# Streaming encoder step on eight cores: token scale taken at the PSUM exit, unsplit fp32 gates in row tiles, full-width short convolution, another order of loads and work

## The chip, the cores and the metric

The kernel runs on the 8 NeuronCores of one Trainium2 chip, one program on all of them. A core has TensorE (matrix products into PSUM), VectorE, ScalarE and GpSimd, and SyncE, whose queue issues nearly all transfers from HBM to SBUF here. The engines run their own streams in order and meet through semaphores. The metric is the device time in microseconds of the slowest core; the profile shows one execution on the slowest core.

## What is computed

One layer of a hybrid encoder in fp32. The input (16 meta tokens, 1024 prompt tokens, and 32 sample tokens with old states) is normalised, projected to five groups of 1024 channels, and goes through an RG-LRU branch and a Conformer branch:

```python
xn = rms_norm(x, pre_g)
u = jnp.einsum('btd,de->bte', xn, w_in)
xr, gr, cv_v, cv_g, gc = jnp.split(u, [...], axis=-1)
xr, rg_buf_new = causal_dwconv(xr, rg_buf, rg_cw, rg_cb)         # width 4
r = sigmoid(xr_heads @ w_a + b_a)                                # 16 heads of 64
i = sigmoid(xr_heads @ w_x + b_x)
log_a = -RG_C * r * softplus(-lam); a = exp(log_a)
bx = sqrt(-expm1(2.0 * log_a)) * (i * xr)
h[t] = a[t] * h[t-1] + bx[t]                                     # over all tokens
y_r = h * silu(gr)
v, cv_buf_new = causal_dwconv(cv_v * sigmoid(cv_g), cv_buf, cv_cw, cv_cb)   # width 31
v = silu(layer_norm(v, cv_lg, cv_lb))
y_c = (v @ cv_w2 + cv_b2) * silu(gc)
y = concat([y_r, y_c]) @ w_out
return x + rms_norm(y, post_g), ...
```

`rms_norm(x, g)` is `x * rsqrt(mean(x*x) + eps) * g`. Its first part is one number per token, the token scale; `g` is one number per channel.

## The kernel before, in words

Channels lie on the partitions (8 blocks of 128, index `c` or `m`), tokens along the free dimension. Each core owns W = 136 tokens. The recurrence needs every earlier token, so each core runs the whole RG-LRU x path over L = 1044 tokens, in NCH = 3 chunks of 348, and everything else over its own tokens alone (166 with the halo of the width-31 convolution, or 136).

The x path is the accurate and costly part. `xh` and `xl` are the normalised input split into a rounded part and the rest (type fp32r), `wh` and `wl` the same for the weights of one block, and `x_chunk(c, i)` multiplies `wh*xh + wh*xl + wl*xh`: 24 matmuls of 348 columns (L339 to L341). ScalarE evicts each chunk twice: to `rg_in`, and to `rg_x` with the first tap of the short convolution (`x_evict`, L574 and L578). VectorE adds the other three taps chunk by chunk (`short_conv`, L973). The result is again split (`rg_high` on ScalarE, L587; `rg_low` on VectorE, L882, output `rg_xl`), the two gate matrices too (`gate_high`, `gate_low`), as block-diagonal 128x128 matrices of two heads, and `gate_chunk(c, i)` makes six matmuls of 348 columns for both gates (L353 to L355).

ScalarE then takes tanh of both gates of a chunk (`gate_tanh`, L597 and L599, into `ra` and `rd`), and once all three chunks of a block are there, `decay` over 1044 tokens (tanh L610, exp L613, square L619), and `root` (L623, with another function table). VectorE does `ix` (L979), `q` (L985), `cut`, `scan` (`b` product L991, scan L1001) and `y_product`.

The own tokens are served by items: ("g", m) and ("v", m) are gate and value of block m of the width-31 convolution, ("gr", m) and ("gc", m) the two SiLU gates. An item is 8 fp32 matmuls (L317) into one of two PSUM banks, read by ScalarE (`in_item`) and joined by VectorE (`glu`). The width-31 convolution is 32 VectorE operations per block (`conv_ops(n)` issues the next n, L943), strewn between other work.

The head: `own` (the own tokens) gives `xn`; for the streamed tokens each chunk is squared (`squares`, L530), summed on TensorE, its root taken, inverted on VectorE (L855), and `part = raw * g * rs` is made (L862), rounded to `xh` (L543) and the rest `xl` (L851). SyncE's queue loads `own`, the chunks, `par` (parameters), weight pairs into a ring of four (`load_pair`, 1 MB each), the x weights (`load_xw`) and the gate weights.

The order on every engine is written out by hand. In step c (2 to 7) TensorE does

```python
x_chunk(c, 0); gate_chunk(c - 1, 2); first item
x_chunk(c, 1); gate_chunk(c, 0);     second item
x_chunk(c, 2); gate_chunk(c, 1);     third item
```

so gate chunks follow the taps of single chunks. The tail is the last gates, `wor` items (output projection of y_r), LayerNorm, `w2` items, `woc` items and the output norm.

## Time and profile before

| | us |
|---|---|
| median of 3 runs (lowest to highest) | 317.92 (311.8 to 318.21) |
| the profiled execution | 312.03 |
| its span, first to last instruction, slowest core | 310.2 |
| spans of the 8 cores | 305.9 to 310.2 |
| VectorE busy / ScalarE busy | 239.4 / 179.9 |
| TensorE busy (matmuls overlap) | 266.1 |

The span begins with the first instruction of the core and ends with its last; 1.8 us of the execution lie around it. Busy time is the union of an engine's instructions. The granted clock of TensorE has a mean of 0.933 on this core, where 1.0 is 2.4 GHz and 0.5 is 1.2 GHz.

### The profile page before, as it was taken

What the parts mean: (1) busy time and instruction counts of PE and PEld (TensorE: products, weight loads), DVE (VectorE), ACT (ScalarE), POOL (GpSimd) and SP (SyncE); (2) the same over time, 40 slices, a digit from 0 to 9 for tenths busy, and PEclk for the clock granted to TensorE, in tenths of its full rate; (3) what the DMA queues carried; (4) which work ended last, traced back from release to release, by engine and by line L of the source; (5) the groups of instructions that cost most, each with busy time, mean ns of one, the idle gap of its engine ahead of it and who ended that gap; (6) DMA issues with size and microseconds to landing.
All of it is one profiled execution on the core that took longest, in us unless ns stands there. A gap on an engine that the chain in (4) does not pass through costs nothing.

```text
span 310.2 us, 4717 instructions; the slowest of 8 cores (305.9 to 310.2 us)
## 1 busy us (share of the span) xinstructions
PE 266.1 (86%) x1734; PEld 256.5 (83%) x1734; DVE 239.4 (77%) x586; ACT 179.9 (58%) x319; POOL 14.4 (5%) x24
## 2 busy tenths in 40 slices
PE   5894778989999299889889879799799799999991
PEld 5784667979999199779779779699699799999990
DVE  1574989999997995999999999989978979121004
ACT  1809596736659558388478578569459484700121
POOL 0000001000000200200200200300000100000000
PEclk9796895999999759999999999989989979999997
DMA  6999880840060330007260005103034435889801
GB/s 154 282 305 315 236 271 1 241 167 2 14 258 2 132 138 0 2 1 273 41 230 2 0 1 193 79 0 138 0 128 146 135 106 176 278 257 284 280 2 72
DMA packets 12918, 41.44 MB, mean 134 GB/s; under 512 B 4064, under 2 KB 8288, under 8 KB 8800
## 3 DMA queue, kind: packets, MB, share of 16 engines
q1 hardware_dynamic: 12608, 41.13, 40.8%
q8 instruction: 14, 0.23, 0.3%
q14 instruction: 8, 0.07, 0.1%
q10 hardware_dynamic: 288, 0.01, 0.1%
...
## 4 chain that ended last, share of the span: by engine, by line
DVE 49%; PE 31%; ACT 9%; DMA 4%; SPq 3%; issue 3%; DVEq 0%
PE ps L317 17%; DVE rg_x L973 9%; DVE conv L943 6%; DVE rb L1001 5%; DVE odd L943 5%; DMA raw<-x_stream 4%; DVE rc L991 3%; PE ps L341 2%; PE ps L339 2%; PE ps L340 2%; DVE xl L851 2%; DVE rg_xl L882 2%; SPq L263 2%; DVE part L862 2%; DVE wl L874 2%
## 5 line engine op out<-in xcount | busy, mean ns | idle before, releaser
L317 PE MATMUL ps<-xn,ring 128*128 128x136 f32 (+1 forms) x512 | 79.3, 314 | 4.1 <-ACT th L510 4.1
L317 PEld LDWEIGHTS ps<-xn,ring 128*128 128x128 f32 x512 | 77.5, 210 | 5.2 <-ACT th L510 4.3
L339 PE MATMUL ps<-xh,wh 128*128 128x348 f32 x192 | 64.0, 334 | 2.9 <-DVE wl L874 1.7
L340 PE MATMUL ps<-xl,wh 128*128 128x348 f32 x192 | 61.7, 321 | 0.0
L341 PE MATMUL ps<-xh,wl 128*128 128x348 f32 x192 | 61.6, 321 | 0.0
L973 DVE SCALAR_TENSOR_TENSOR rg_x<-rg_in,par,rg_x 128x348 f32<-128x348 f32 x72 | 41.5, 577 | 2.8 <-ACT rg_x L578 2.8
L943 DVE SCALAR_TENSOR_TENSOR conv<-vin,par,conv 128x136 f32<-128x136 f32 x120 | 42.8, 356 | 0.0
L943 DVE SCALAR_TENSOR_TENSOR odd<-vin,par,odd 128x136 f32<-128x136 f32 x112 | 40.1, 358 | 0.1
L339 PEld LDWEIGHTS ps<-xh,wh 128*128 128x128 f32 x192 | 36.2, 189 | 4.0 <-DVE wl L874 2.0
L353 PE MATMUL ps<-rg_xh,gate_h 128*128 128x348 f32 x48 | 18.1, 378 | 22.3 <-DVE rg_xl L882 21.8
L340 PEld LDWEIGHTS ps<-xl,wh 128*128 128x128 f32 x192 | 36.2, 189 | 0.0
L341 PEld LDWEIGHTS ps<-xh,wl 128*128 128x128 f32 x192 | 36.1, 188 | 0.0
L353 PEld LDWEIGHTS ps<-rg_xh,gate_h 128*128 128x128 f32 x48 | 9.6, 201 | 26.1 <-DVE rg_xl L882 24.9
L587 ACT ACTIVATE rg_xh<-rg_x 128x348 fp32r<-128x348 f32 x24 | 11.9, 498 | 21.0 <-DVE rg_x L973 21.0
L597 ACT ACTIVATE ra<-ps,par 128x348 f32<-128x348 f32 x24 | 13.3, 552 | 15.1 <-PE ps L355 15.0
L761 ACT ACTIVATE o_sq<-ps 128x136 f32<-128x136 f32 x8 | 2.3, 291 | 29.9 <-PE ps L317 29.9
L574 ACT ACTIVATE rg_in<-ps 128x348 f32<-128x348 f32 x24 | 10.9, 455 | 14.5 <-PE ps L341 12.8
L1001 DVE TENSOR_TENSOR_SCAN rb<-ra,rc 128x1040 f32<-128x1040 f32 x8 | 18.6, 2321 | 0.0
L355 PE MATMUL ps<-rg_xh,gate_l 128*128 128x348 f32 x48 | 16.7, 349 | 0.0
L851 DVE TENSOR_TENSOR xl<-part,xh 128x348 fp32r<-128x348 f32 x24 | 12.0, 520 | 5.9 <-ACT xh L543 5.9
L354 PE MATMUL ps<-rg_xl,gate_h 128*128 128x348 f32 x48 | 16.6, 346 | 0.0
L543 ACT ACTIVATE xh<-part 128x348 fp32r<-128x348 f32 x24 | 11.3, 493 | 7.8 <-DVE part L862 7.7
...
## 6 DMA issues: line engine op xcount, KB each, us to landing
...
gate_w<-gate SPq DMA_DIRECT2D x2, 256.0 KB, 15.6
...
```

The source lines that it names most:

```text
L317: mm = pe.matmul(out, ring[:, p % N_RING, h, k], rhs(k), start=start and k == 0, stop=stop and k == KT - 1, skip_group_check=shared)
L339: pe.matmul(out, wh[:, b, k], xh[:, k, cols(j)], start=k == 0, stop=False)
L340: pe.matmul(out, wh[:, b, k], xl[:, k, cols(j)], start=False, stop=False)
L341: mm = pe.matmul(out, wl[:, b, k], xh[:, k, cols(j)], start=False, stop=k == KT - 1)
L353: pe.matmul(out, gate_h[:, c % 2, m], rg_xh[:, n % 2], start=True, stop=False)
L354: pe.matmul(out, gate_h[:, c % 2, m], rg_xl[:, n % 2], start=False, stop=False)
L355: mm = pe.matmul(out, gate_l[:, c % 2, m], rg_xh[:, n % 2], start=False, stop=True)
L597: A(ra[:, c % 2, cols(j)], ps[:, GATE_BANK[0], 0:CH], ACT.Tanh, scale=0.5, bias=par[:, c, Q_BA:Q_BA + 1]).then_inc(gates_read, 1)
L851: TT(xl[:, k, cols(j)], part[:, (i * KT + k) % N_PART], xh[:, k, cols(j)], ALU.subtract)\
L943: STT(out=out, in0=src, scalar=w, in1=out, op0=ALU.mult, op1=ALU.add).then_inc(cv_taps, 1)
L973: STT(out=x, in0=rg_in[:, j * CH + k:j * CH + k + CH], scalar=par[:, c, P_RW + k:P_RW + k + 1], in1=x, op0=ALU.mult, op1=ALU.add).then_inc ...
L1001: dve.tensor_tensor_scan(rb[:, SCAN0:L], ra[:, c % 2, SCAN0:L], rc[:, SCAN0:L], 0.0, ALU.mult, ALU.add)\
```

## The change

1. `xh` and `xl` are made from `raw * g` alone, without the token scale. `chunk_high` reads `raw` on ScalarE with `g` as its scale, `chunk_low` makes `raw * g - xh` in one VectorE operation; `part` goes. The inverse mean square goes to a row `rs` of all 1044 tokens (`rs_inverted`, three reciprocals straight from PSUM), and one square root over it. `x_evict` is now one VectorE operation per block: three PSUM banks times `rs`, to `rg_in`.
2. ScalarE's `tap(c)` makes the first tap over 1044 tokens from `rg_in`; VectorE's `short_tap(c, k)` the other three, over 1044 tokens each.
3. The gates are plain fp32: `gate_chunk` takes `gate_w` and `rg_x` as they are, 64 rows (one head) at a time, in two halves of 174 columns; the output of one head has both gates, 64 partitions each, so that `gate_tanh` is four instructions on 64 partitions. The splits of both operands go.
4. Loads, items and all engines' orders are rewritten. A step c now begins with the items of `GAPS[c]`, then gate chunks of block c alternate with x chunks of block c + 1. The squares of all three chunks go through one path.

```diff
             sp.dma_start(own[:, :, :], x_own).then_inc(own_loaded, 16)
-            load_chunk(0)
             sp.dma_start(par[:, :, 0:PAR], par_in).then_inc(par_loaded, 16)
             load_pair(0)
+            load_pair(1)
+            load_chunk(0)
+            load_xw(0)
+            load_pair(2)
             load_chunk(1)
-            load_pair(1)
-            load_xw(0)
             load_chunk(2)
-            load_pair(2)
+            load_pair(3)
...
             def gate_chunk(c, i):
...
-                pe.wait_ge(rg_lo, n + 1)
-                pe.wait_ge(gw_lo, 2 * c + 2)
...
+                if i == 0:
+                    pe.wait_ge(rtaps, RPAD * (c + 1))
                 if n > 0:
-                    pe.wait_ge(gates_read, 2 * n)
-                for m in range(2):
-                    out = ps[:, GATE_BANK[m], 0:CH]
-                    pe.matmul(out, gate_h[:, c % 2, m], rg_xh[:, n % 2], start=True, stop=False)
-                    pe.matmul(out, gate_h[:, c % 2, m], rg_xl[:, n % 2], start=False, stop=False)
-                    mm = pe.matmul(out, gate_l[:, c % 2, m], rg_xh[:, n % 2], start=False, stop=True)
+                    pe.wait_ge(gates_read, 4 * n)
+                for t in range(2):
+                    for head in range(2):
+                        r = slice(64 * head, 64 * head + 64)
+                        mm = pe.matmul(ps[:, GATE_BANK[head], t * HCH:(t + 1) * HCH], gate_w[r, c],
+                                       rg_x[r, c % 2, i * CH + t * HCH:i * CH + (t + 1) * HCH], start=True, stop=True)
                 mm.then_inc(gates, 1)
...
+            for c in range(KT - 1):
+                for item in GAPS[c]:
                     in_item(item)
+                for i in range(NCH):
+                    gate_chunk(c, i)
+                    x_chunk(c + 1, i)
...
+                for head in range(2):
+                    r = slice(64 * head, 64 * head + 64)
+                    A(ra[r, c % 2, cols(i)], ps[0:64, GATE_BANK[head], 0:CH], ACT.Tanh, scale=0.5,
+                      bias=par[r, c, Q_BA:Q_BA + 1]).then_inc(gates_read, 1)
+                    A(rd[r, cols(i)], ps[64:P, GATE_BANK[head], 0:CH], ACT.Tanh, scale=0.5,
+                      bias=par[r, c, Q_BX:Q_BX + 1]).then_inc(gates_read, 1)
...
+            def x_evict(c):
...
+                TT(chunks(rg_in[:, RPAD:RPAD + L]), ps[:, 0:NCH, 0:CH], chunks(rs[:, :]), ALU.mult)\
+                    .then_inc(x_read, 1)
...
+            for c in range(KT):
+                x_evict(c)
+                set_x(c)
+                if c > 0:
+                    b_product(c - 1)
...
+                short_tap(c, 2)
+                if c > 0:
+                    set_b(c - 1)
+                conv_ops(1)
+                short_tap(c, 1)
+                conv_ops(1)
+                short_tap(c, 0)
+                if c > 0:
+                    scan(c - 1)
+                    conv_ops(1)
+                    y_product(c - 1)
+                step_glus(c)
+                if c + 2 < KT:
+                    weight_low(c + 2)
+                if c < KT - 1:
+                    conv_ops(18)
+                    ix(c)
+                    conv_ops(8)
+                    q(c)
+                    cut(c)
+                    conv_ops(4)
```

VectorE where a block's taps are made, in the middle of the program. Before, for the last chunk of a block (L958 `set_x`, L973 a tap, L991 `b` product, L996 `set_b`, L1001 scan):

```order
L958 TENSOR_TENSOR rg_in<-rg_in,par 128x3
L943 SCALAR_TENSOR_TENSOR odd<-vin,par,odd 128x136
L973 SCALAR_TENSOR_TENSOR rg_x<-rg_in,par,rg_x 128x348
L943 SCALAR_TENSOR_TENSOR conv<-vin,par,conv 128x136
L973 SCALAR_TENSOR_TENSOR rg_x<-rg_in,par,rg_x 128x348
L943 SCALAR_TENSOR_TENSOR odd<-vin,par,odd 128x136
L973 SCALAR_TENSOR_TENSOR rg_x<-rg_in,par,rg_x 128x348
L991 TENSOR_TENSOR rc<-rc,rg_x 128x1044
L943 SCALAR_TENSOR_TENSOR conv<-vin,par,conv 128x136
L996 SCALAR_TENSOR_TENSOR rc<-rc,keep,par 128x1
L943 SCALAR_TENSOR_TENSOR odd<-vin,par,odd 128x136
L1001 SCALAR_TENSOR_TENSOR rb<-ra,rc 128x1040
```

Now, for a whole block (L698 `x_evict`, L705 `set_x`, L738 `b_product`, L713 a tap, L744 `set_b`, L750 the scan, L756 `y_product`):

```order
L698 TENSOR_TENSOR rg_in<-ps,rs 128x1044
L705 TENSOR_TENSOR rg_in<-rg_in,par 128x3
L738 TENSOR_TENSOR rc<-rc,rg_x 128x1044
L713 SCALAR_TENSOR_TENSOR rg_x<-rg_in,par,rg_x 128x1044
L744 SCALAR_TENSOR_TENSOR rc<-rc,keep,par 128x1
L678 SCALAR_TENSOR_TENSOR conv<-vin,par,conv 128x136
L713 SCALAR_TENSOR_TENSOR rg_x<-rg_in,par,rg_x 128x1044
L678 SCALAR_TENSOR_TENSOR odd<-vin,par,odd 128x136
L713 SCALAR_TENSOR_TENSOR rg_x<-rg_in,par,rg_x 128x1044
L750 SCALAR_TENSOR_TENSOR rb<-ra,rc 128x1040
L678 SCALAR_TENSOR_TENSOR conv<-vin,par,conv 128x136
L756 TENSOR_TENSOR sgr<-rb,sgr 128x136
```

What were chunks of 348 is one eviction and three taps of 1044, and the `b` product stands ahead of the taps, the scan behind them.

TensorE where a block's gates begin. Before (L353 to L355 a gate chunk, L317 an item, L339 to L341 an x chunk):

```order
L339 MATMUL ps<-xh,wh 128x348
L340 MATMUL ps<-xl,wh 128x348
L341 MATMUL ps<-xh,wl 128x348
L353 MATMUL ps<-rg_xh,gate_h 128x348
L354 MATMUL ps<-rg_xl,gate_h 128x348
L355 MATMUL ps<-rg_xh,gate_l 128x348
L353 MATMUL ps<-rg_xh,gate_h 128x348
L354 MATMUL ps<-rg_xl,gate_h 128x348
L355 MATMUL ps<-rg_xh,gate_l 128x348
L317 MATMUL ps<-xn,ring 128x166 x8
L339 MATMUL ps<-xh,wh 128x348
L340 MATMUL ps<-xl,wh 128x348
```

Now (L278 three items, L317 a gate chunk, L299 to L301 an x chunk of the next block):

```order
L278 MATMUL ps<-xn,ring 128x166 x16
L278 MATMUL ps<-xn,ring 128x136 x8
L317 MATMUL ps<-rg_x,gate_w 128x174 x4
L299 MATMUL ps<-xh,wh 128x348
L300 MATMUL ps<-xl,wh 128x348
L301 MATMUL ps<-xh,wl 128x348
```

The three items of a step stand together ahead of its first gate chunk, and gate chunks have four short matmuls in place of six.

ScalarE around a block's decay. Before (L610, L613 and L619 are `decay`, L574 and L578 evictions, L597 and L599 gate tanhs, L587 `rg_high`, L623 `root`):

```order
L610 ACTIVATE rb<-ra,par 128x1044
L613 ACTIVATE ra<-ra,par 128x1044
L574 ACTIVATE rg_in<-ps 128x348
L578 ACTIVATE rg_x<-ps,par 128x348
L619 ACTIVATE rc<-ra 128x1044
L597 ACTIVATE ra<-ps,par 128x348
L599 ACTIVATE rd<-ps,par 128x348
L587 ACTIVATE rg_xh<-rg_x 128x348
L513 ACTIVATE th<-ps 128x136
L514 ACTIVATE vh<-ps 128x136
L732 ACT_TABLE_LOAD
L623 ACTIVATE rc<-rc 128x1044
```

Now (L484 and L486 the gate tanhs of the last chunk, L496 to L502 `decay`, L507 `root`, L471 `tap`, L438 the first item):

```order
L484 ACTIVATE ra<-ps,par 64x348
L486 ACTIVATE rd<-ps,par 64x348
L496 ACTIVATE rb<-ra,par 128x1044
L499 ACTIVATE ra<-ra,par 128x1044
L502 ACTIVATE rc<-ra 128x1044
L505 ACT_TABLE_LOAD
L507 ACTIVATE rc<-rc 128x1044
L562 ACT_TABLE_LOAD
L471 ACTIVATE rg_x<-rg_in,par 128x1044
L438 ACTIVATE th<-ps 128x166
```

Evictions and gate tanhs of other chunks no longer stand between the parts of `decay`, and the first tap and the items come after `root`.

## Rows read from the trace of the kernel before

**Rows 1.** The page: busy time of engines, and GB/s in 40 slices.

```profile
PE 266.1 (86%) x1734; PEld 256.5 (83%) x1734; DVE 239.4 (77%) x586; ACT 179.9 (58%) x319; POOL 14.4 (5%) x24
...
DVE  1574989999997995999999999989978979121004
...
GB/s 154 282 305 315 236 271 1 241 167 2 14 258 2 132 138 0 2 1 273 41 230 2 0 1 193 79 0 138 0 128 146 135 106 176 278 257 284 280 2 72
```

**Rows 2.** Timeline of TensorE: start, length, line, tiles, shape, count.

```profile
111.08 3.83 PE L317 MATMUL ps<-xn,ring 128*128 128x136 f32 x16
...
115.27 0.32 PE L339 MATMUL ps<-xh,wh 128*128 128x348 f32 x1
...
115.74 0.32 PE L339 MATMUL ps<-xh,wh 128*128 128x348 f32 x1
...
152.48 2.42 PE L317 MATMUL ps<-xn,ring 128*128 128x166 f32 x16
```

**Rows 3.** Windows: a steady step and the tail, busy time of each engine.

```profile
core 5: us, PE busy (x) PEld busy (x) DVE busy (x) ACT busy (x) POOL busy (x), PEclk, DMA share, GB/s
175.50:199.60 24.10, 20.81 (x138) 20.24 (x138) 23.30 (x62) 16.91 (x29) 2.02 (x4) 1.00 0.24 88
269.40:303.00 33.60, 33.42 (x287) 33.22 (x287) 2.87 (x8) 3.77 (x16) 0.00 (x0) 1.00 0.68 210
```

**Rows 4.** Waits of TensorE: in total, times, longest.

```profile
PE ps L353 <- DVE rg_xl L882: 21.8, 10, 6.7
```

**Rows 5.** Groups on VectorE: busy us, mean ns, idle before.

```profile
L973 DVE SCALAR_TENSOR_TENSOR rg_x<-rg_in,par,rg_x 128x348 f32<-128x348 f32 x72 | 41.5, 577 | 2.8 <-ACT rg_x L578 2.8
...
L862 DVE SCALAR_TENSOR_TENSOR part<-raw,par,rs 128x348 f32<-128x348 f32 x24 | 13.4, 578 | 0.1
...
L882 DVE TENSOR_TENSOR rg_xl<-rg_x,rg_xh 128x348 fp32r<-128x348 f32 x24 | 12.4, 518 | 0.0
...
L979 DVE SCALAR_TENSOR_TENSOR rg_x<-rd,rg_x 128x1044 f32<-128x1044 f32 x8 | 9.9, 1243 | 0.3 <-ACT rd L599 0.3
...
L855 DVE RECIPROCAL rs<-rs 128x348 f32<-128x348 f32 x3 | 7.0, 2328 | 2.0 <-ACT rs L538 2.0
...
L908 DVE TENSOR_TENSOR gate_l<-gate_w,gate_h 64x128 fp32r<-64x128 f32 x16 | 4.5, 283 | 0.2
...
L1109 DVE TENSOR_TENSOR conv<-conv,ps 128x1088 f32<-128x1088 f32 x1 | 1.3, 1289 | 0.1
```

**Rows 6.** Timeline of VectorE: two conv operations, one after the other.

```profile
152.42 0.35 DVE L943 SCALAR_TENSOR_TENSOR odd<-vin,par,odd 128x136 f32<-128x136 f32 x1
152.69 0.35 DVE L943 SCALAR_TENSOR_TENSOR conv<-vin,par,conv 128x136 f32<-128x136 f32 x1
```

**Rows 7.** Groups on ScalarE.

```profile
L578 ACT ACTIVATE rg_x<-ps,par 128x348 f32<-128x348 f32 x24 | 15.3, 638 | 0.0
...
L597 ACT ACTIVATE ra<-ps,par 128x348 f32<-128x348 f32 x24 | 13.3, 552 | 15.1 <-PE ps L355 15.0
...
L543 ACT ACTIVATE xh<-part 128x348 fp32r<-128x348 f32 x24 | 11.3, 493 | 7.8 <-DVE part L862 7.7
...
L610 ACT ACTIVATE rb<-ra,par 128x1044 f32<-128x1044 f32 x8 | 10.0, 1255 | 0.0
...
L619 ACT ACTIVATE rc<-ra 128x1044 f32<-128x1044 f32 x8 | 8.6, 1071 | 0.0
...
L550 ACT ACTIVATE wh<-xw 128x1024 fp32r<-128x1024 f32 x8 | 8.4, 1056 | 0.1
...
L530 ACT ACTIVATE sq<-raw 128x1392 f32<-128x1392 f32 x6 | 7.9, 1359 | 4.0 <-DMA raw<-x_stream 4.0
...
L560 ACT ACTIVATE gate_h<-gate_w 64x128 fp32r<-64x128 f32 x16 | 4.9, 304 | 0.2
```

**Rows 8.** Windows of 1 us after a wait of TensorE: its granted clock.

```profile
111.00:112.00 1.00, 1.00 (x6) 1.00 (x6) 1.00 (x3) 0.69 (x2) 0.00 (x0) 0.50 0.22 90
115.00:116.00 1.00, 1.00 (x8) 1.00 (x7) 1.00 (x5) 0.98 (x3) 0.00 (x0) 1.00 0.00 0
```

702 lines of the change are left out of this document (240 added, 462 removed).

## The prediction

> **What bounds the kernel now.** I read the busy times first: TensorE 266.1 us and VectorE 239.4 us of a span of 310.2 [rows 1]. TensorE's figure misleads, since its matmuls overlap: a matmul of 348 columns lasts 0.32 us, yet the next start on L339, three matmuls on, is only 0.47 us later, so one costs 0.16 us [rows 2]. The windows say more. One step of the steady part (175.5 to 199.6) takes 24.1 us, VectorE is busy for 23.3 of it, and TensorE's row count times its true pace is only some 20 [rows 3]. The waits agree: the longest of TensorE inside the steps is for `rg_xl`, VectorE's last write before a gate chunk, 21.8 us in 10 waits, the longest 6.7 [rows 4]. So from about 28 us to 247 us, where VectorE's slices read 9 nearly throughout [rows 1], its own work is the bound. From 269.4 to 303.0 it is TensorE (33.42 busy of 33.60) [rows 3], and the change leaves that tail alone.
>
> **What leaves and what comes, on VectorE.** A steady step loses nine short taps of 348 columns (9 x 0.577), three `rg_xl` splits (3 x 0.518) and two `gate_l` splits (2 x 0.283): 7.3 us. It gains three full-width taps (each like the 1044-wide operation at 1.24) and one eviction times the token scale (like the 1088-wide one that reads PSUM, 1.29): 5.0 us [rows 5]. Net -2.3 us. The steps also carry 39 conv operations where steps 3 to 5 of before carry 34; five more at 0.27 us (the distance between two starts, [rows 6]) are +1.35. So a step with conv work needs 24.1 - 0.8 - 2.3 + 1.35 = 22.4 us of VectorE without idle, and 23.2 if the idle stays. Conv runs out in step 5, after which it is far less. In the head the 24 `part` products go, `xl` becomes one operation from `raw`, while `weight_low`, the reciprocals (2.33 each) and the sums of squares stay, with one sum more (1392 and 696 elements, 2.4 us at the 1044-wide pace). Over the whole kernel: taps 41.5 to 29.8, evictions +10.3, `rg_xl` -12.4, `gate_l` -4.5, `part` -13.4, `xl` +1.5, sum +2.4, together some -28 us of 239 [rows 5].
>
> **TensorE.** Before, a gate chunk is 6 matmuls of 348 columns, 6 x 0.16 = 0.96 us. After, it is 4 fp32 matmuls of 174 columns on 64 rows each, and each fp32 matmul shows as two instructions, as the projections do: 16 instructions of 166 columns last 2.42 us, some 0.135 between starts [rows 2]. Eight at 0.14 are 1.15 us if the two row tiles take turns. If two tiles run at once it is half, 0.57. No row of before has a row tile. I take 0.7, the overlapped end and one drain of 0.16 on top, and keep 0.57 and 1.15 for the range. The Trainium skill ("TensorE: Matmul & The Clock Gate", Part 3) says that matmuls on different row groups run concurrently, which would put the chunk at the lower end and the sum 0.13 x 3 x 7 = 2.7 us lower; no row here can show it.
>
> **ScalarE.** It loses both evictions of each chunk and the `rg_xh` and `gate_h` splits, and gains one 1044-wide first tap. It has 12 gate tanhs of 64 partitions per step instead of 6 of 128. I cost one at the same 0.55 us (0.45 between starts), because the copy to `gate_h` of 128 columns on 64 partitions takes 0.304 us, and the copy to `xh` of 348 columns on 128 takes 0.493, so that fewer partitions save nothing visible [rows 7]; the bound below is half. ScalarE stays at some 16 us of a step, no bound by its sum.
>
> **The new chain, which decides.** The order rows show what was not so before: one eviction for all three chunks, then all taps, and only then the next gate chunk. Before, TensorE always had a chunk or an item for which the taps of another chunk were ready. I follow one step from T, the start of the first gate chunk of block c.
> 1. TensorE: gate, x chunk, gate, x chunk, gate = 3 x 0.7 + 2 x 24 x 0.16 + 0.15 drain = 9.9 us. The third x chunk follows and is off the chain.
> 2. ScalarE: four gate tanhs 1.9, then `decay`: tanh 1.26, exp 1.26, square 1.07 [rows 7] = 5.6 with the semaphores between. `ix` and eight conv operations on VectorE (3.3 us) hide behind it.
> 3. VectorE: `q` 1.2, `cut` 0.15, four conv 1.1, eviction 1.25, `set_x` 0.15, `b_product` 1.2; beside that one ScalarE's first tap (1044-wide Identity, some 1.35 by the 0.638 of 348 columns against 0.552 for a tanh), which adds 0.25; three taps of 1.16, `set_b` and two conv 0.85 = 9.6.
> Sum 25.1 us. VectorE's own work (22.4 to 23.2) lies inside it: it idles before `ix`. The x chunk that ends at 14 has long been done when the eviction comes, so `q` and the four conv operations queued ahead of that eviction delay TensorE.
>
> TensorE has 11.5 + 2.1 + 6 = 19.7 us of work in these 25.1, and so waits 5 us, 3 of them in one piece between the second and the third item, whose bank is read only after ScalarE's first tap. Before, after 6.7 us of waiting [rows 4], the granted clock stood at half, 1.2 GHz, and 16 instructions of 136 columns took 3.83 us where 16 of 166 take 2.42 at 2.4 GHz; from 115 us on it was full again [rows 2, 8]. Most of this falls on the third item, which has room; I add 0.5 us per step for what reaches the chain (0 to 1.5 for the range).
> In blocks 4 to 6 the third item's tanh waits for the first item's glu, which VectorE does after the scan, and the first gate tanh is queued behind it: +0.9 each. Blocks 5 and 6 save the four conv operations ahead of the eviction and, in 6, those between taps: -2.7 in all.
> Seven steps: 25.1 + 6 x 25.6 + 2.7 - 2.7 = 178.7 us.
>
> **The head.** `par` now lands before the chunks, so `xn` is ready some 2 us sooner, at 15.6, and four items run at once. But the first token chunk lands behind both weight pairs (own, `par`, two pairs and the chunk are 4.5 MB; at the 282 to 315 GB/s of [rows 1] and with the first us lost, some 21 us), and ScalarE works chunk by chunk: two squares of 1.36, eight `xh` of 0.49 (0.45 between starts), a weight split of 1.06 [rows 7], with items between them that TensorE has not done yet. Chunk 0 is split at 34.5, chunk 1 at 50.6, chunk 2 at 60.9. After that come VectorE's sums (2.4), TensorE's sum at 1.2 GHz (2.7, after 4 us of waiting) and the last x chunk (5.2, half of it at 1.2 GHz): 71.3. Eviction, first tap and three taps with conv work between end at 78.3, which is T of block 0. If the clock holds and the splits overlap better it is 72.
>
> **The tail.** From T of block 7: `gate`, `wor` 0 (waits for the last `y_product`, 2.95, and takes 1.6), gate, `wor` 1, gate end at 9.1, each gate waiting for the tanhs of the one before. Tanhs 11.0, decay 14.7, `q` 15.9, root 17.1, and only behind root ScalarE's LayerNorm square, 18.2; its sum 20.1; VectorE is with `b_product` and the scan until 21.1; then reciprocal, product, scale, tanh and the last product as now: 29.3. From the first w2 matmul (269.4) to the end (310.2) nothing changes: 40.8 us. Together 70.1.
>
> **Sum.** 78.3 + 178.7 + 70.1 = 327.1 us of span, plus the 1.8 us by which the profiled execution (312.03) exceeds its span: 329 us, 1.054 of it. The median of the runs shown is 317.92, 1.9% above the profiled execution, so the same ratio on the median would be 335.
>
> **The rivals.**
> *VectorE stays the bound.* If the chain is under VectorE's work, five steps cost 22.4 to 23.2 and the two last some 20 each: 155, and 78.3 + 155 + 70.1 + 1.8 = 305; with before's idle 310. This is the side of faster or no change. It decides at a chain of 22.9 us, 2.2 below mine: tanhs on 64 partitions at half (-1.0), gates at 0.57 (-0.4) and no clock loss (-0.5) come near it. If the head too is done at 72, it is 299 to 304. For it: 28 us of VectorE work are gone in all. Against it: every piece of the chain is a measured duration.
> *The row tiles don't overlap.* A gate chunk at 1.15 adds 0.45 x 3 x 7 = 9.5 us: 338. The other way to this time is that the array empties at each change between 128-row and 64-row work: a drain is the 0.16 us by which a matmul outlasts the next start, six per step, some five on the chain, 0.8 x 7 = 6 us: 335. The Trainium skill ("TensorEngine Tiling (Array Packing)", Key Properties) says that a change of tiling mode drains TensorE, and speaks for this. No row of before has such a change.
> *The chain as I have it, but an easy head and no clock loss*: 72 + 175.7 + 69.5 + 1.8 = 319.
>
> **Chances.** My forecast 0.43 (329), row tiles in turn or drained 0.22 (335 to 338), easy head 0.14 (319), VectorE bound 0.12 (305 to 310), VectorE bound with the short head 0.09 (299 to 304). About 2% is what a measurement of this kernel tells from no change: 306 to 318. Above 318 lie the first two and most of the third: slower 0.74. Below 306: faster 0.11. Between: 0.15. The range leaves out the fastest case and part of the one before it, and takes in both gate costs, with the worst clock loss: 308 to 342.
>
> **What would show it.** Right: TensorE's longest waits inside a step are for `rg_x` of VectorE's tap line, some 5 us per step with the item wait; VectorE waits for `rd` (ScalarE) before `ix`; steps of 25 to 26 us; the first gate chunk near 78 us; VectorE busy near 211 us though the span grows. Wrong: steps of 23 us with VectorE full, or gates far outside 0.57 to 1.15 us per chunk.

## The result, and the profile after

The changed kernel takes 343.6 us (median of 4 runs, 343.37 to 344.16), the kernel before on the same chip 314.9 (311.28 to 318.21). The ratio is 1.1032, with a 95% interval of 1.1002 to 1.1061. The forecast was 329 us, the range 308 to 342: the sign was right, and the loss is nearly twice as large as forecast (10.3% for 5.4%).

The profiled execution took 343.4 us. Cores 6 and 7 show a lower mean granted clock than the other six. Such pairs, at 0.81 over long stretches, come and go between runs of most kernels below, so that a median can hold runs which such a pair made longer, while a ratio is taken from the runs they touched least; where too few of these were left no ratio is given, and the steps and spans of the other cores are compared.

```profile
core 1: 335.1 us, clock 0.914
...
core 6: 340.7 us, clock 0.856
core 7: 341.6 us, clock 0.846
```

The page answers to [rows 1]: TensorE shows more busy time (284.8 for 266.1), VectorE less (222.3 for 239.4), but its slices no longer read 9 throughout. A fall comes back once in each step.

```profile
PE 284.8 (83%) x1770; PEld 267.2 (78%) x1770; DVE 222.3 (65%) x480; ACT 178.4 (52%) x282; POOL 6.0 (2%) x24
...
DVE  0655868786599689969959789888705707321004
```

I follow the steps by the starts of the first gate chunk of each block (L317). On core 7 they are at 78.42, 105.94, 133.48, 161.02, 188.56, 215.64, 242.10 and 268.08: seven steps of 27.5 to 26.0, 189.7 us. On core 1 they run from 73.36 to 262.84 with steps of 26.11, 27.83, 26.12, 27.65, 27.94, 26.28 and 27.55, 189.5 us. The first is at 78.4 on the slowest core (forecast 78.3), and the tail from the last is 73.5 us (forecast 70.1).

The windows of one step on each of the two cores and of three stretches of core 7, to set beside [rows 3]:

```profile
core 1: us, PE busy (x) PEld busy (x) DVE busy (x) ACT busy (x) POOL busy (x), PEclk, DMA share, GB/s
127.30:153.42 26.12, 21.13 (x145) 19.66 (x145) 23.72 (x57) 17.09 (x24) 0.64 (x2) 1.00 0.04 8
```

```profile
core 7: us, PE busy (x) PEld busy (x) DVE busy (x) ACT busy (x) POOL busy (x), PEclk, DMA share, GB/s
133.48:161.02 27.54, 24.36 (x144) 22.67 (x144) 23.72 (x57) 17.09 (x24) 0.63 (x2) 0.81 0.00 1
80.00:92.00 12.00, 12.00 (x72) 11.06 (x72) 6.28 (x20) 6.51 (x12) 0.00 (x0) 0.81 0.12 48
...
192.00:205.00 13.00, 13.00 (x90) 12.18 (x89) 10.13 (x32) 10.02 (x16) 0.00 (x0) 1.00 0.00 1
```

VectorE has 23.7 us of work in a step of 26.1 to 27.5, and no engine is full: a chain sets the step, as forecast. Its pieces in the step of core 1 from 99.47 to 127.30 can be read from TensorE's timeline (start, length, line, count, idle before):

```profile
99.47 1.53 PE L317 MATMUL ps<-rg_x,gate_w 64*128 64x174 f32 x8 [1.14 <-DVE rg_x L713]
...
105.74 0.32 PE L301 MATMUL ps<-xh,wl 128*128 128x348 f32 x1
105.99 0.86 PE L317 MATMUL ps<-rg_x,gate_w 64*128 64x174 f32 x8
106.78 0.43 PE L299 MATMUL ps<-xh,wh 128*128 128x348 f32 x1
...
110.79 0.86 PE L317 MATMUL ps<-rg_x,gate_w 64*128 64x174 f32 x8
...
115.52 4.68 PE L278 MATMUL ps<-xn,ring 128*128 128x166 f32 x32
123.19 3.48 PE L278 MATMUL ps<-xn,ring 128*128 128x136 f32 x16 [2.99 <-ACT th L438]
127.30 0.86 PE L317 MATMUL ps<-rg_x,gate_w 64*128 64x174 f32 x8 [0.63 <-DVE rg_x L713]
```

ScalarE's, from the last gate tanhs on (L484, L486), through decay (L496 to L502), root (L507) between two table loads, the first tap (L471) and the item reads (L438, L442):

```profile
111.70 0.55 ACT L484 ACTIVATE ra<-ps,par 64x348 f32<-64x348 f32 x1 [2.54 <-PE ps L317]
112.27 0.55 ACT L486 ACTIVATE rd<-ps,par 64x348 f32<-64x348 f32 x1
...
116.58 1.07 ACT L502 ACTIVATE rc<-ra 128x1044 f32<-128x1044 f32 x1
117.67 1.28 ACT L505 ACT_TABLE_LOAD   x1
118.97 1.07 ACT L507 ACTIVATE rc<-rc 128x1044 f32<-128x1044 f32 x1
120.06 1.28 ACT L562 ACT_TABLE_LOAD   x1
121.55 1.26 ACT L471 ACTIVATE rg_x<-rg_in,par 128x1044 f32<-128x1044 f32 x1 [0.20 <-DVE rg_in L705]
122.83 0.31 ACT L438 ACTIVATE th<-ps 128x166 f32<-128x166 f32 x1
123.03 0.31 ACT L442 ACTIVATE vh<-ps 128x166 f32<-128x166 f32 x1
```

VectorE's, from `q` (L723) over the eviction (L698), `b_product` (L738) to the last tap (L713):

```profile
117.68 1.25 DVE L723 SCALAR_TENSOR_TENSOR rc<-rc,rb 128x1044 f32<-128x1044 f32 x1 [0.29 <-ACT rc L502]
...
120.08 1.24 DVE L698 TENSOR_TENSOR rg_in<-ps,rs 128x1044 f32<-128x1044 f32 x1
...
121.43 1.25 DVE L738 TENSOR_TENSOR rc<-rc,rg_x 128x1044 f32<-128x1044 f32 x1
122.84 1.31 DVE L713 SCALAR_TENSOR_TENSOR rg_x<-rg_in,par,rg_x 128x1044 f32<-128x1044 f32 x1 [0.16 <-ACT rg_x L471]
...
125.95 1.30 DVE L713 SCALAR_TENSOR_TENSOR rg_x<-rg_in,par,rg_x 128x1044 f32<-128x1044 f32 x1
```

From decay's end at 117.65 two strands run to the next gates. VectorE's ends with the last tap at 127.25. ScalarE's goes through root, two table loads and the first tap to the reads of an item, and from there over TensorE's third item, which ends at 126.67. The gate chunk at 127.30 needs both, and they are 0.6 us apart. In the next step the item is at full clock, and they are 2.0 apart:

```profile
149.31 2.12 PE L278 MATMUL ps<-xn,ring 128*128 128x136 f32 x16 [2.99 <-ACT th L438]
...
153.42 0.86 PE L317 MATMUL ps<-rg_x,gate_w 64*128 64x174 f32 x8 [1.99 <-DVE rg_x L713]
```

The two strands also meet once before that, at ScalarE's first tap. It needs VectorE's eviction with `set_x` (done at 121.51) and ScalarE free of root and its second table load (done at 121.34): it waited 0.20 us for VectorE. So what VectorE could gain ahead of this tap ends after 0.2 us, unless ScalarE comes sooner too.

The forecast gave a length only to the first strand. Of its signs, VectorE's wait for `rd` ahead of `ix` came (33.5 us in 8 waits in the list below). The steps are over its 25 to 26 us, TensorE waits longer for the item reads (15.4 and 9.0 us) than for the taps (7.4), and VectorE's busy time is 222.3 us for the 211 named.

The waits on core 1 (in total, times, longest), to set beside [rows 4]:

```profile
ACT ra L484 <- PE ps L317: 38.2, 19, 3.0
DVE rg_x L718 <- ACT rd L486: 33.5, 8, 11.2
...
ACT th L441 <- DVE sgr L651: 19.2, 3, 6.6
...
PE ps L278 <- ACT vh L442: 15.4, 4, 4.0
PE ps L278 <- ACT th L438: 9.0, 3, 3.0
PE ps L317 <- DVE rg_x L713: 7.4, 8, 2.0
```

Groups of core 7, for [rows 5, 7]; the durations of single instructions are near those forecast (1.24, 0.55 and 1.29):

```profile
L713 DVE SCALAR_TENSOR_TENSOR rg_x<-rg_in,par,rg_x 128x1044 f32<-128x1044 f32 x24 | 31.3, 1302 | 3.2 <-ACT rg_x L471 3.2
L486 ACT ACTIVATE rd<-ps,par 64x348 f32<-64x348 f32 x48 | 26.3, 549 | 1.2
...
L698 DVE TENSOR_TENSOR rg_in<-ps,rs 128x1044 f32<-128x1044 f32 x8 | 9.9, 1240 | 1.4 <-PE ps L301 1.4
```

### The profile page after: what moved, and what is told of

The parts are those of the page before. It is cut to its first block, busy times and chain, and to the rows that moved or that the text cites. A ratio compares the mean times of both kernels' runs of the same rounds, so it can differ in the third digit from the quotient of the medians.

```text
span 341.6 us, 4566 instructions; the slowest of 8 cores (335.1 to 341.6 us)
## 1 busy us (share of the span) xinstructions
PE 284.8 (83%) x1770; PEld 267.2 (78%) x1770; DVE 222.3 (65%) x480; ACT 178.4 (52%) x282; POOL 6.0 (2%) x24
## 4 chain that ended last, share of the span: by engine, by line
PE 47%; ACT 25%; DVE 20%; issue 5%; DMA 2%; DVEq 0%; ACTq 0%
PE ps L278 17%; PE ps L299 7%; PE ps L317 6%; DVE rg_x L713 6%; PE ps L300 6%; PE ps L301 6%; ACT rd L486 4%; ACT rb L496 3%; ACT ra L499 3%; ACT rc L502 3%; ACT ra L484 2%; ACT rg_x L471 2%; ACT xh L457 2%; DVE rc L723 2%; DVE rg_in L698 2%
## 5 line engine op out<-in xcount | busy, mean ns | idle before, releaser
L278 PE MATMUL ps<-xn,ring 128*128 128x166 f32 (+1 forms) x512 | 84.8, 334 | 22.7 <-ACT vh L442 14.8
L278 PEld LDWEIGHTS ps<-xn,ring 128*128 128x128 f32 x512 | 82.0, 225 | 25.1 <-ACT vh L442 15.6
L299 PE MATMUL ps<-xh,wh 128*128 128x348 f32 x192 | 69.9, 364 | 7.3 <-DVE wl L641 6.4
L301 PE MATMUL ps<-xh,wl 128*128 128x348 f32 x192 | 66.2, 345 | 0.0
L299 PEld LDWEIGHTS ps<-xh,wh 128*128 128x128 f32 x192 | 40.8, 213 | 13.2 <-DVE wl L641 7.4
L484 ACT ACTIVATE ra<-ps,par 64x348 f32<-64x348 f32 x48 | 26.1, 545 | 39.0 <-PE ps L317 38.3
L301 PEld LDWEIGHTS ps<-xh,wl 128*128 128x128 f32 x192 | 40.9, 213 | 0.0
L713 DVE SCALAR_TENSOR_TENSOR rg_x<-rg_in,par,rg_x 128x1044 f32<-128x1044 f32 x24 | 31.3, 1302 | 3.2 <-ACT rg_x L471 3.2
L718 DVE SCALAR_TENSOR_TENSOR rg_x<-rd,rg_x 128x1044 f32<-128x1044 f32 x8 | 10.0, 1247 | 34.9 <-ACT rd L486 34.9
L317 PE MATMUL ps<-rg_x,gate_w 64*128 64x174 f32 x192 | 24.4, 381 | 6.0 <-DVE rg_x L713 4.6
L486 ACT ACTIVATE rd<-ps,par 64x348 f32<-64x348 f32 x48 | 26.3, 549 | 1.2
L317 PEld LDWEIGHTS ps<-rg_x,gate_w 64*128 64x128 f32 x192 | 17.0, 218 | 11.7 <-DVE rg_x L713 6.4
L750 DVE TENSOR_TENSOR_SCAN rb<-ra,rc 128x1040 f32<-128x1040 f32 x8 | 18.6, 2319 | 0.0
L578 ACT ACTIVATE o_sq<-ps 128x136 f32<-128x136 f32 x8 | 2.3, 290 | 29.9 <-PE ps L278 29.9
L278 PEld LDWEIGHTS ps<-sgr,ring 128*128 128x128 f32 x112 | 15.7, 218 | 1.9 <-issue 1.9
L278 PE MATMUL ps<-sgr,ring 128*128 128x136 f32 x112 | 16.2, 309 | 1.1 <-issue 1.1
L278 PE MATMUL ps<-conv,ring 128*128 128x136 f32 x128 | 15.1, 280 | 1.6 <-DVE conv L871 1.6
```

What stands on the lines that cost most here:

```text
L278: mm = pe.matmul(out, ring[:, p % N_RING, h, k], rhs(k), start=start and k == 0, stop=stop and k == KT - 1, skip_group_check=shared)
L299: pe.matmul(out, wh[:, b, k], xh[:, k, cols(i)], start=k == 0, stop=False)
L301: mm = pe.matmul(out, wl[:, b, k], xh[:, k, cols(i)], start=False, stop=k == KT - 1)
L317: mm = pe.matmul(ps[:, GATE_BANK[head], t * HCH:(t + 1) * HCH], gate_w[r, c], rg_x[r, c % 2, i * CH + t * HCH:i * CH + (t + 1) * HCH], sta ...
L484: A(ra[r, c % 2, cols(i)], ps[0:64, GATE_BANK[head], 0:CH], ACT.Tanh, scale=0.5, bias=par[r, c, Q_BA:Q_BA + 1]).then_inc(gates_read, 1)
L486: A(rd[r, cols(i)], ps[64:P, GATE_BANK[head], 0:CH], ACT.Tanh, scale=0.5, bias=par[r, c, Q_BX:Q_BX + 1]).then_inc(gates_read, 1)
```

## The experiments

Ratios are to runs of the kernel before on the same chip; the changed kernel's is 1.1032.

### e1: the chain cut on both engines

```diff
                 decay(c)
+                if c + 1 < KT:
+                    tap(c + 1)
+                    in_item(GAPS[c + 1][0])
+                    in_item(GAPS[c + 1][1])
                 root(c)
...
-                    conv_ops(18)
+                    conv_ops(22)
                     ix(c)
-                    conv_ops(8)
+                    conv_ops(2)
+                    x_evict(c + 1)
+                    set_x(c + 1)
+                    conv_ops(2)
                     q(c)
                     cut(c)
-                    conv_ops(4)
```

VectorE's `b_product`, `set_b` and scan of the block before go behind the three taps; in the last four blocks the first item's `glu` goes ahead of them.

> The changed kernel with its chain cut: the eviction of block c+1, its first tap and the first two items stand ahead of root(c), and VectorE makes the taps before the b product and the scan of the block before. All operations and their sizes are those of the changed kernel. Theory (the serial chain gates, tanhs and decay, eviction and taps is what sets a step): what leaves the chain of a step is q and cut (1.35 us), the b product (1.2), root's and its table loads' share, and some conv operations (1.1), so steps fall from 26-27.5 us to 22.5-24.5, where VectorE's own 21-22 us is next, and the whole to 315-325 us. Rival A (row tiles of the gates or the granted clock set the step, TensorE being full): 340-346. Rival B (the head and tail hold the loss): 340-344. Above 346: the new order makes TensorE wait for ScalarE's items.

Measured: 327.1 us median (317.7 to 328.2), ratio 1.0268 (1.0142 to 1.0394), which rests on two runs of 317.7 and 320.9. Cores with a mean clock of 0.92 and more have spans of 309 to 314. The profiled execution had all cores at 0.81 during the steps, and even so its steps are 24.0 us, 3.5 less than core 7's at the same clock; TensorE is now busy for all of such a step (24.00 of 24.00 us on core 3). The theory holds: with the same operations at the same widths the steps fall, so they are a matter of order.

### e2: part 3 alone on the kernel before

```diff
-                for m in range(2):
-                    out = ps[:, GATE_BANK[m], 0:CH]
...
+                for t in range(2):
+                    for head in range(2):
+                        r = slice(64 * head, 64 * head + 64)
+                        mm = pe.matmul(ps[:, GATE_BANK[head], t * h:(t + 1) * h], gate_w[r, c],
...
-            rg_high(0, 2)
```

All `rg_high`, `rg_low`, `gate_high` and `gate_low` calls go.

> The kernel before with part 3 of the change alone: gates as plain fp32 row tiles of 64 rows, four tanhs of 64 partitions, no splits of gate operands. VectorE loses 3 x 0.518 + 2 x 0.283 = 2.1 us of a step, ScalarE loses six splits and gains six tanhs (about +1 us at 0.57), TensorE's gate chunk costs 0.99 for 0.96. Theory (VectorE bounds the steps of the kernel before, and part 3 costs TensorE nothing): 7 steps x 1.5 to 2.1 faster, 300-307 us, 0.955-0.98 of the kernel before. Rival (row tiles and 64-partition tanhs are themselves a good part of the 30 us lost): 318-330 us, slower than the kernel before.

Measured: 288.3 us, ratio 0.9265 (0.9234 to 0.9295), the fastest kernel of this study and faster than both. A step in its trace (core 5, columns as in [rows 3]):

```profile
125.92:147.29 21.37, 20.83 (x145) 19.53 (x145) 21.37 (x57) 18.32 (x30) 2.65 (x2) 1.00 0.35 128
```

VectorE is busy for all of 21.37 us; a step of before is 24.13 long at the same place. Row tiles and 64-partition tanhs took nothing, and the gain is more than I expected: VectorE's busy time falls by 2.0 us a step (from 23.40), and 0.7 us of idle go with it. So part 3 is worth some 23 us (0.0735 of 312) where VectorE is the bound.

### e3: filler work in TensorE's waits

```diff
+            def filler(count):
+                for _ in range(count):
+                    pe.matmul(ps[:, SUM_BANK, 0:P], ones[:, :], ones[:, :], start=True, stop=True)
```

> The changed kernel with matmuls of ones by ones into the bank of sums, in steps 1 to 6: 12 between the second and the third item (where TensorE waits 2 to 4 us for ScalarE's first tap) and 5 between the third item and the first gate chunk. They keep TensorE at work over the waits and compute nothing that is used. Theory (after such waits the granted clock falls to half and the first gate chunk and part of the x chunk pay 1.5 us for it in about every second step): steps of cores 0 to 5 become 26.1 us throughout, minus 3 to 6 us in all, 337-341. Rival A (the half clock lies where TensorE has room): 342-345. Rival B (more work brings more of the stretch where the granted clock reads 0.81): 345-352.

Measured: 348.9 us median (344.0 to 353.5). The theory is seen on the cores at full clock: they have steps of 26.11, 26.13, 26.13, 26.13, 26.83, 26.29 and 26.55 (core 2), 184.2 for 189.5 us in all, and cores at a mean clock of 0.94 and more take 328 to 334. The half clock after a wait thus costs 1.5 us in about every second step. The whole is as long as rival B has it: in each run two to six cores are at 0.84 to 0.87 and take 341 to 352, and they set the time. That the filler brings them there is not shown, since e4, which has no filler, has two to six cores at 0.81 to 0.85 in each of its runs too. Where a core is at 0.81, though, the filler costs time: steps of 28.5 us (core 1) for 27.5 on core 7 of the changed kernel. Filler is no cure.

### e4: another order in the head

```diff
             weight_high(0)
-            in_item(START_ITEMS[4])
             squares(1, 0)
             chunk_high(1, range(0, HALF))
-            in_item(START_ITEMS[5])
             squares(1, 1)
             chunk_high(1, range(HALF, KT))
             weight_high(1)
+            in_item(START_ITEMS[4])
+            in_item(START_ITEMS[5])
```

> The changed kernel with another order in the head: ScalarE makes the squares and splits of token chunk 1 and the second weight split before it reads items 4 and 5, and VectorE does chunk 1's rest and sums before twelve conv operations and the first reciprocal. Theory (in the head ScalarE waits up to 12.3 us for item 4, which stands behind x_chunk(0, 0) on TensorE, and all later chunks are late by that): first gate chunk at 68-72 us instead of 78.4, total 334-338. Rival (the head is set by the loads and the x chunks of block 0 at half clock): first gate chunk stays at 76-78, total 341-344.

Measured: 346.6 us median (340.4 to 349.0). In the profiled run the first gate chunk is at 69.7 to 74.3 us (mean of the eight cores 72.1, changed kernel 76.0), and the mean span is 334.6 for 338.4. So 4 us, half of what I expected, and none that this measurement of the whole can show.

### e5: e1, e4 and the LayerNorm square ahead of root(7)

```diff
+                if c == KT - 1:
+                    act.wait_ge(ln_centred, 1)
+                    A(zbuf[:, :, :], conv[:, :, :], ACT.Square).then_inc(ln_sq, 1)
                 root(c)
```

> The untied steps of e1, the head of e4, and in the tail ScalarE's LayerNorm square ahead of root(7) (1.1 us of root and a table load leave the way to the LayerNorm sum), together in one kernel. In e1 the cores at full granted clock had spans of 309 to 316 us against 335 to 342 of the changed kernel, with the first gate chunk near 75; e4 moved that gate chunk about 4 us forward. Theory (the losses lie one behind the other and add): cores at full clock 303-309 us, the whole at 308-316, no faster than the kernel before. Rival (the head's gain is given back because the splits of the first weights and token chunks are no longer what the steps wait for): 315-321, as e1 alone.

Measured: 321.8 us, ratio 1.0157 (1.0037 to 1.0276). Cores at a clock of 0.92 take 310 to 315, as in e1: the rival's case, the head's gain does not reach the end. On core 1 steps grow from 22.1 to 23.7 us, and the w2 products of the tail take 19.28 us at a reduced clock where they take 15.09 in the changed kernel. What holds the clock down there stays open.

### e6 and e11: part 1 by chunks on top of e2

```diff
-                    A(xh[:, k, cols(chunk_order(0)[i])], part[:, (i * KT + k) % N_PART], ACT.Copy).then_inc(x_hi, 1)
+                    A(xh[:, k, cols(chunk_order(0)[i])], raw[:, k, cols(chunk_order(0)[i])], ACT.Copy,
+                      scale=par[:, k, P_G:P_G + 1]).then_inc(x_hi, 1)
...
+                TT(rg_in[:, RPAD + j * CH:RPAD + (j + 1) * CH], ps[:, j, 0:CH], rs[:, cols(j)], ALU.mult)\
+                    .then_inc(x_read, 1)
```

> e2 (the kernel before with row-tile gates) and part 1 of the change, chunk by chunk: xh and xl from the unscaled tokens, VectorE takes each chunk of 348 out of PSUM times the token scale, ScalarE makes the first tap of that chunk from the scratch row. VectorE loses the part products (24 x 0.49 = 11.8 us, all in the head) and gains 24 evictions at some 0.5 (12 us, 1.5 in each step); ScalarE loses the plain eviction (24 x 0.455). Theory (part 1 is a shift of work from the head to steps that VectorE bounds): first gate chunk 5 to 8 us sooner, steps 21.4 to 22.9, the whole 286-292, level with e2's 288. Rival (the eviction on VectorE is the costly part of the change, as it ties TensorE to VectorE's queue): steps of 24 or more, 300-310.

> e6 (row-tile gates and token scale at the exit, by chunks, on the kernel before) with its head mended: in e6 VectorE waited 14.2 us for the split of the first weights ahead of the first token chunk, and the second gate chunk came 11 us after the first. Now the first token chunk's rest goes first. In e6 the steps from the second on took 22.84 for e2's 21.4. Theory (part 1 costs 1.4 to 1.5 us of VectorE in each step and gives back less in the head): 293-303. Rival (the head gives all of it back): 284-290, level with or below e2.

Measured: e6 316.5 us, ratio 1.0066 (1.0019 to 1.0112), and e11, with the head mended, 311.0, 0.9972 (0.9942 to 1.0003), where e2 has 0.9265. The steps are as expected (22.7 to 22.8 for 21.4, VectorE full), but the first two are 21.4 and 25.5 where e2's are 12.9 and 21.9. In e11 the first gate chunk is at 64.0 to 66.3, 3 us sooner than in e2; the second comes 11 us behind it, 7.7 of them in one wait for VectorE's taps (core 1):

```profile
75.43 1.53 PE L354 MATMUL ps<-rg_x,gate_w 64*128 64x174 f32 x8 [7.68 <-DVE rg_x L976]
```

Each time is above both of its cases: as arranged here, part 1 costs 23 us. How much of that is my placing of block 0's evictions was not tried further.

### e7: VectorE's order alone

```diff
                     ix(c)
-                    conv_ops(8)
+                    conv_ops(6)
+                    x_evict(c + 1)
+                    set_x(c + 1)
                     q(c)
```

The `b` product goes behind the taps as in e1; ScalarE is left as it was.

> Half of e1: only VectorE's order is changed (eviction and set_x of the next block ahead of q, cut and four conv operations; the b product and its set behind the three taps), ScalarE keeps its order, so its first tap still stands behind root, and root waits for q, which now comes 1.4 us later. By my reading of the chain the b product was hidden beside the first tap and is worth nothing, and what the eviction gains root gives back: steps 0 to 1 us shorter, the whole 337-344. Rival (VectorE's queue ahead of the eviction is by itself what TensorE waits for, as the prediction put it): 2.4 us of each step, 325-330.

Measured: 357.8 us median, ratio 1.1183 (1.0905 to 1.1462). The interval is wide and takes in the changed kernel's 1.1032, so the steps have to tell: not a gain of 2.4 us, and not even nothing, but 26.2 to 30.4. `q`, and with it root, now comes later, and the first tap stands behind root: in a step of core 5 it starts 4.1 us behind decay's end for 3.9 in the changed kernel, and VectorE, whose eviction is done long before, waits for it; the third item ends at 180.7 us, behind the last tap (180.5).

```profile
176.19 1.30 DVE L713 SCALAR_TENSOR_TENSOR rg_x<-rg_in,par,rg_x 128x1044 f32<-128x1044 f32 x1 [2.48 <-ACT rg_x L471]
```

What the forecast named as the delay, `q` and the conv operations ahead of the eviction, is worth nothing by itself.

### e8: the heads' matmuls in turn

```diff
-                for t in range(2):
-                    for head in range(2):
+                for head in range(2):
+                    for t in range(2):
```

> The changed kernel with the four matmuls of a gate chunk in the order head 0, head 0, head 1, head 1, so that neighbours use the same 64 rows. In the changed kernel the chunk takes 0.86 us and costs 0.99 between two x chunks. If the two row tiles now overlap in part, the chunk becomes 1.1 to 1.2 us long and costs 1.3, of which two or three chunks lie on the chain: plus 0.6 to 0.9 us a step, 347-350. If they take turns already, nothing changes: 342-345.

Measured: 351.7 us median (346.9 to 354.9). The trace is clear: a gate chunk takes 0.87 us for 0.86, and the first steps at full clock are 26.15 for 26.11.

```profile
81.27 0.87 PE L317 MATMUL ps<-rg_x,gate_w 64*128 64x174 f32 x8
82.07 0.43 PE L299 MATMUL ps<-xh,wh 128*128 128x348 f32 x1
```

The order of the row tiles changes nothing. The median lies above both cases, by pairs of cores at a lower clock; cores at a mean clock of 0.905 and more have spans of 331 to 342 us, in the changed kernel 335 to 342.

### e9: part 3 undone in the changed kernel

```diff
+                rg_high(c, 0)
+                rg_high(c, 1)
...
                 short_tap(c, 0)
+                conv_ops(2)
+                rg_low(c, 0)
```

with `gate_chunk` and `gate_tanh` as they were before.

> The changed kernel with part 3 undone: gates from split operands with block-diagonal matrices, six matmuls of 348 columns a chunk, two tanhs of 128 partitions, the splits back on ScalarE and VectorE. VectorE gains 3 x 0.518 + 2 x 0.283 = 2.1 us of a step, as in the kernel before. Theory (in the new order the chain and not VectorE's sum sets the step): on the chain stand one more split (1.0 us with the two conv operations that cover ScalarE's half) and two tanhs fewer (1.2 us), a gate chunk costs the same 0.96 to 0.99, so nothing moves: 340-347, although the same part alone took 25 us off the kernel before. Rival A (row tiles or 64-partition tanhs cost the change its time): 325-335. Rival B (VectorE's sum still counts): plus 7 x 2 us, 355-360.

Measured: 348.0 us, ratio 1.1175 (1.1142 to 1.1209), 1.4 points above the changed kernel: 4 us, where the same part is worth 23 us in e2. Steps of 25.6 to 29.0. The theory holds nearly (its case ended at 347); a part that frees VectorE is worth much where VectorE is full, and little here.

### e10: part 2 undone

```diff
+                    x_evict(c + 1, 0)
+                    conv_ops(4)
+                    short_conv(c + 1, 0)
+                    x_evict(c + 1, 1)
+                    conv_ops(2)
                     ix(c)
+                    short_conv(c + 1, 1)
```

> The changed kernel with part 2 undone: eviction times the token scale, first tap and the other three taps by chunks of 348, chunks 0 and 1 of the next block while TensorE is still at the gates of this one; only chunk 2's eviction (0.5), first tap and three taps (1.5) stand behind decay. ScalarE's order is otherwise the same: root, the last first tap, then the items. VectorE has 3 x 0.577 x 3 for 3 x 1.24 and three evictions, +1.5 us of a step. Theory (the width of the eviction and taps makes the tie): VectorE's piece of the chain falls from 9.6 to 5.5, but ScalarE's root and item reads behind decay keep TensorE's third item back, so steps of 23.5 to 25.5 instead of 26.1 to 27.5, the whole 322-334. Rival A (the new order of engines is the tie and the width is nothing): 340-346. Rival B (the chain was only the width): steps of 22 to 23, 305-315.

Measured: 347.5 us, ratio 1.1124 (1.1074 to 1.1174): rival A, by 1.5 us above its case. Though two thirds of the eviction and taps now lie before decay, steps are 24.9 to 27.9. TensorE's last rows before a gate chunk on core 1 say why:

```profile
150.78 2.78 PE L278 MATMUL ps<-xn,ring 128*128 128x136 f32 x16 [3.87 <-ACT th L437]
153.48 1.53 PE L316 MATMUL ps<-rg_x,gate_w 64*128 64x174 f32 x8
```

The taps of chunk 0 were made long ago; it is the third item, 3.9 us late for ScalarE's item read behind root, two table loads and the tap, that the gate chunk is queued behind. Behind decay, `q` stands 1.1 us later than in the changed kernel, and root with it, which takes the rest of the gain.

### e12: ScalarE's item reads alone

```diff
                 decay(c)
+                if c + 1 < KT:
+                    in_item(GAPS[c + 1][0])
+                    in_item(GAPS[c + 1][1])
                 root(c)
```

> The changed kernel with one thing moved, on ScalarE alone: the first two items of the next gap are read ahead of root and its two table loads, so that TensorE's third item need not wait for root and the first tap. VectorE's order and the first tap are as in the changed kernel. In its trace (core 1, step from 100 us) the third item starts at 123.19, ends at 126.7 and the gate chunk starts at 127.30, when VectorE's last tap has ended: two strands from decay to the next gates, 0.6 us apart. Theory (two strands of equal length, ScalarE's root, loads, tap, item reads and TensorE's third item beside VectorE's q, eviction and taps): cutting ScalarE's alone leaves VectorE's, steps of 25.5 to 27, the whole 336-344. Rival (the changed kernel's steps are set by ScalarE's strand, VectorE's has room): steps of 24 or less, 320-328.

Measured: 372.4 us median (365.8 to 375.6), steps of 28.8 to 31.7, on core 1 213.2 us in all for 189.5. Both cases miss. The rows of core 1 show the cause:

```profile
127.98 0.31 ACT L442 ACTIVATE vh<-ps 128x166 f32<-128x166 f32 x1 [1.95 <-PE ps L278]
...
129.61 1.07 ACT L507 ACTIVATE rc<-rc 128x1044 f32<-128x1044 f32 x1
...
131.99 1.26 ACT L471 ACTIVATE rg_x<-rg_in,par 128x1044 f32<-128x1044 f32 x1
```

The second read waits for TensorE's second item, root and the first tap are now behind it, and VectorE's taps wait for the first tap, which starts 6.6 us behind decay's end (125.40) for 3.9 in the changed kernel: 2.7 us on VectorE's strand. It shows again that the strands cross at the first tap, and that here the reads can't be moved without it. As a test of ScalarE's strand alone it is therefore not clean.

### e13 and e14: both strands cut, with chunk-wise taps

e13 is e10 with e12's move, where the first taps of chunks 0 and 1 are already made; e14 also joins the first item (`glu`) behind the eviction of the last chunk in blocks 4 to 7:

```diff
                 x_evict(c, 2)
                 set_x(c)
+                early = 1 if c >= 4 else 0
+                step_glus(c, GAPS[c][:early])
```

> e10 (evictions and taps by chunks, VectorE's strand cut by some 4 us) with the same move on ScalarE as in e12. In e10 the steps stayed at 26 to 27.5 and TensorE waited 3.9 us for ScalarE's read of the first item before its third item. Theory (two strands of equal length; each cut alone does nothing, both together do): steps of 23 to 24.5, where VectorE's 24 us of work are next, the whole 318-330. Rival (the chunks do not shorten VectorE's strand, since the extra operations fill it): 336-347.

> e13 with one VectorE operation moved: in the last four blocks the first item's join stands behind the eviction of the last chunk instead of behind the scan. In e13 the second to fourth steps are 23.6 to 24.1 us, as two cut strands should give, but the last three are 27.6 to 29.2, and there ScalarE waits 5.3 us for that join before it reads the third item, with the gate tanhs queued behind. Theory (a third tie, of the items' join behind the scan): the last three steps fall to 22.5 to 24.5, the whole 320-327. Rival (the last steps are long for another reason): 333-340.

Measured: e13 337.6 us, ratio 1.089 (1.08 to 1.0981), in the rival's range, but its steps are not the rival's: 23.6, 23.9 and 24.1 in the middle, as two strands should give, then 29.2, 28.2 and 27.6. There ScalarE waits 5.3 us for a join behind the scan, with the gate tanhs queued behind it:

```profile
179.25 0.28 ACT L440 ACTIVATE th<-ps 128x136 f32<-128x136 f32 x1 [5.27 <-DVE sgr L663]
```

e14 takes 322.0 us, ratio 1.0328 (1.0293 to 1.0364). Its steps on core 1 are 20.8, 23.6, 23.9, 24.1, 23.9, 23.7 and 21.1, 161.1 us for 189.5, and in the middle VectorE is full (columns as in [rows 3]):

```profile
122.00:146.00 24.00, 21.19 (x146) 19.74 (x148) 23.81 (x64) 17.50 (x26) 0.63 (x2) 1.00 0.02 7
```

e12's move, which made the steps 24 us longer, and e10's, which gained nothing, gain 22 us together and with this join. Three ties hold the changed kernel's steps, the third of them in blocks 4 to 6 alone, and one cut shows little until the others are made. e1 cuts the same three in another way, and keeps the full width.

## Why the prediction missed

**The bound of before: right.** VectorE's sum set the steps. e2 takes 2.0 us of it away and the step falls from 24.1 to 21.4.

**The head: right on the slowest core.** 78.3 forecast, 78.4 measured there, 72.7 to 79.0 over the eight. The path agrees too: on core 7 chunks 1 and 2 are split at 49.9 and 61.0 us for 50.6 and 60.9, and the last tap ends at 77.9 for 78.3. Only the last half microsecond is another's: TensorE's items end at 78.5. The 4 us that e4 found come from a wait of 12.3 us of ScalarE for an item, which I had counted in.

**VectorE's piece of the chain: right in size.** 9.6 us forecast, 9.65 measured (117.65 to 127.30). That the first tap finds ScalarE free was luck: root and its two table loads, which the forecast does not count there, end 0.2 us before VectorE is ready for it.

**VectorE's work: too low.** 23.7 us a step for 22.4, and 222.3 in all for the 211 named. The forecast took away the durations of what left, 0.577 for a short tap. But instructions overlap, and in the kernel before the next one starts 0.49 us behind a short tap (core 5):

```profile
130.46 0.58 DVE L973 SCALAR_TENSOR_TENSOR rg_x<-rg_in,par,rg_x 128x348 f32<-128x348 f32 x1
130.95 0.37 DVE L943 SCALAR_TENSOR_TENSOR odd<-vin,par,odd 128x136 f32<-128x136 f32 x1
```

By such distances (0.43 for a split) some 6.3 us left a step and not 7.3, which is 1.0 of the 1.3 missing. The sum of durations came out as forecast; the time that the engine is busy did not. It cost this forecast nothing, since the chain sets the steps, but it priced the first rival too low.

**The step that failed: "9.9 + 5.6 + 9.6 = 25.1, plus 0.5 of clock", and with it "the third item, which has room".** The seven steps took 189.7 us for 178.7. Three terms and one missing strand:
- TensorE's piece was sized 9.9 and is 10.5 in the steps without half clock. A gate chunk costs 0.98 between two x chunks (gate chunks start 4.80 apart, and the 24 matmuls between them are 24 x 0.159 = 3.82), not 0.7. This is under the 1.15 of taking turns, and there are gaps at both ends: the gate chunk starts 0.25 behind the last x matmul for 0.16 within a chunk, and the first x matmul after it is 0.27 ahead of the second. The gap at the end is no matter of row tiles, since in the kernel before the first x matmul behind an item of full height is 0.27 ahead of the second too (130.51 and 130.78 on core 5). The one at the start is: an item follows an x matmul after 0.16. The Trainium skill ("TensorEngine Tiling (Array Packing)", Key Properties) says that a change of tiling mode drains TensorE; the gap at the start agrees, with some 0.1 us, the one at the end does not show it. It ("TensorE: Matmul & The Clock Gate", Part 3) also says that matmuls on different row groups run concurrently; e8's unchanged 0.87 us in either order does not show that here.
- ScalarE's piece is 5.95 for 5.6: gate tanhs of 64 partitions start 0.57 apart, where I took 0.45 from before. These two give 1.0 us a step, 7 us in all.
- The clock: 3 us forecast, some 6.6 on core 1 (four of its seven steps are 1.3 to 1.8 longer than 26.1 to 26.3), and as much in another form on core 7, where the granted clock reads 0.81 up to 178 us and gate chunks start 5.44 us apart for 4.80.
- The third item's room is 2.0 us in a step at full clock and 0.6 where the item takes 3.48 us at half clock. It changed this sum little, since VectorE's strand is still the longer one nearly everywhere (in two steps of core 7 the third item ends last, by 0.1 and 0.3 us), but it made the reasoning wrong: by the forecast, moving the eviction ahead of `q` or making the taps by chunks should pay, and e7 and e10 show that neither does.

**The tail: 3.4 us too short.** 73.5 for 70.1. The variance sum that I ended at 20.1 us from T takes 3.99 us at half clock after a wait of 4.14, and ends 24.2 us from T.

```profile
288.32 3.99 PE L385 MATMUL ps<-zbuf,ones 128*128 128x136 f32 x16 [4.14 <-ACT zbuf L565]
```

**The rival of VectorE as the bound** fell as a forecast but is what e14 makes true, with 24 us a step and not 22.4: VectorE's work was 23.7 already, and the chunk-wise form has more operations. **The rival of the row tiles** (335 to 338) had the direction of the first term, but by e2 and e8 they are not what costs: the same gates make the kernel before 7% faster.

Where the loss comes from can be followed by the times, from 312 us before over 288.3 (e2) and 311.0 (e11) to 343.6. Part 3 gives some 23 us in the order of before; part 1 takes as much back there (e11, as arranged); and the new order with its full-width taps costs some 32, of which e14 recovers 22. The width alone is not the cost: e1 keeps it, and its two runs of 317.7 and 320.9 recover 23 to 26. The other 7 to 11 of the 32 us stay without a cause. The parts don't add, and e9 shows it: part 3's 23 us are 4 in the new order.

**The range** ended at 342: it gave width to the gates and to the clock, and none to the spacing of the tanhs (0.35 x 7 = 2.5 us) or to the tail (3.4).
